# A two-layer encoder step: top-k by a bit search, the indexer's work in the projection stage, and mixer keys prepared between the first heads

## The chip, the core and the metric

The kernel runs on one core of a Trainium2 chip. The metric is the device time of one execution in microseconds. Engines are named as in the profile: PE is TensorE (PEld its weight loads), DVE VectorE, ACT ScalarE, POOL GpSimd, SP SyncE, which issues most DMAs. The clock of TensorE is either 1.2 or 2.4 GHz; the profile shows what was granted as a share of the upper level.

## What is computed

1024 prompt frames and 64 sample frames pass through two layers. The second layer's mixer chooses keys for each query; this is the part at issue:

```python
def indexer_scores(qi, wi, ki):
    s = jnp.einsum('bqhd,bsd->bqhs', qi, ki)
    return jnp.einsum('bqhs,bqh->bqs', relu(s), wi) * (IDX_DIM ** -0.5 * IDX_HEADS ** -0.5)

# prompt: 128 queries a block; a key is visible if its 64-frame chunk is not after the query's
sc = where(key_chunk <= q_chunk, indexer_scores(qi, wi, ki), -inf)
_, idx = top_k(sc, 256)          # sample: 320 keys (256 cached + 64 own), the best 80
o = softmax(q . k[idx] * HEAD_DIM ** -0.5) . v[idx]      # 16 heads of 64, 4 key heads
y = o @ w_out;  x = layer_norm(ALPHA * x + y)
```

All of it is in float32.

## The kernel before

Tokens are tiled by 128: eight prompt tiles and one sample tile of 64 rows. A kernel of blocks that end in a barrier runs: layer 0's projection, mixer and MLP, then `block_c_in` (the projection of layer 1), `block_c_mixer`, and layer 1's output product and MLP. Products in float32 are made of three products of a high and a low half.

`block_c_in` multiplies the tokens by `c_w_in` in four chunks j of columns (indexer columns 324 wide, keys and values 512, queries 2 x 512), each over nine token tiles; TensorE rotates through PSUM banks 0 to 3, and VectorE applies rope and empties a bank. A `Stream` brings the weights in quarters of a chunk: SP loads a raw piece into one of two buffers (`load`: piece n waits until piece n-2 has been split), ACT writes the high half into one of `W_SLOTS` = 5 slots (`split_hi`: waits until the slot's last piece was used by the last token tile), DVE the low half (`split_lo`). `early` pieces are in place before. Beside chunk j = 1, TensorE turns the indexer's keys (`beside`) and makes the indexer's products of the first three ranked tiles (`ITEMS_AT`); ACT applies relu and DVE adds the head (`Ranking.mix`).

The ranking: each round takes the eight largest of a row (`find`, MAX8) and overwrites them (`mark`, MATCH_REPLACE8); 32 rounds give 256 keys, ten the sample's 80. What was taken becomes the mask (`close`). Rounds of ranks 0 and 1 run beside chunks 2 and 3, the others in the mixer, dealt out over the heads by `spread`.

`block_c_mixer` takes the tiles in the order 0, 1, sample, 7, 6, 5, 4, 3, 2; this text calls the places p0 to p8, and heads x = 0 to 143, sixteen in each. Their keys number 128, 256, 320, 1024, 896, 768, 640, 512 and 384. Tiles 0 and 1 see at most 256 keys and need no ranking; ranks m = 0 to 6 are p2 to p8. A head is: products on TensorE (`scores`, L2034, L2035), DVE adds the mask and takes the row's bound (L1921), ACT's exponential (L1850), TensorE's transposes (L1985), ACT's copies (L1812), TensorE's product with the values (L2058). TensorE and ACT run one or two heads ahead (`deep`: two, where a head needs one bank). Ahead of the heads, the prologue (L2062 to L2082 on TensorE) splits and turns the keys of all eleven slots of 128 (`k_high` on ACT, low half on POOL, L1797), the first queries, and the indexer's keys again; the indexer's products of ranks 3 to 6 run between the heads (`items_at`), as do `queries` of the next tile (four groups of four transposes). Each engine works in program order.

Of the kernel before, what the change touches and what calls it, by code (L numbers as in the profile page):

```python
# [127 lines left out]
class Room:  # L128
# [5 lines left out]
    def take(self, name, shape, dtype=F32):  # L134
        size = 4 * int(np.prod(shape[1:]))
# [9 lines left out]
def encoder(nc, aps):  # L145


    with ExitStack() as ctx:
# [41 lines left out]
        early_1 = EarlyPieces(nc, ctx, "out1_", [top_at - piece, top_at + 4 * IDX_WIDTH[0]], aps["c_w_out"], 0, COLS)  # L190
# [27 lines left out]
class Stream:  # L218
# [4 lines left out]
    def __init__(self, nc, c, tag, room, w, chunks, done, early=(), early_arrived=None):  # L223
# [6 lines left out]
        self.hi = room.take("w_hi", [P, W_SLOTS, QUARTER, COLS], F32R)  # L230
        self.lo = room.take("w_lo", [P, W_SLOTS, QUARTER, COLS], F32R)
# [20 lines left out]
    def split_hi(self, act, n):  # L252
# [5 lines left out]
        if n >= W_SLOTS:  # L258
            j, q = divmod(n - W_SLOTS, 4)
# [4 lines left out]
        act.copy(self.hi[:, n % W_SLOTS, :, 0:w], self.raw_piece(n)).then_inc(self.hi_made, 1)  # L264

    def split_lo(self, dve, n):
        w = self.chunks[n // 4][1]
        dve.wait_ge(self.hi_made, n + 1)
        dve.tensor_tensor(self.lo[:, n % W_SLOTS, :, 0:w], self.raw_piece(n),
                          self.hi[:, n % W_SLOTS, :, 0:w], ALU.subtract).then_inc(self.lo_made, 1)  # L270

    def next_pieces(self, j):

        return range(4 * j + W_SLOTS, min(4 * j + 4 + W_SLOTS, self.n))

    def product(self, pe, out, t, j, xt_hi, xt_lo):
# [3 lines left out]
        for q in range(4):  # L280
# [3 lines left out]
            s = n % W_SLOTS  # L284
# [8 lines left out]
        mm.then_inc(self.done, 1)  # L293
# [1033 lines left out]
class Ranking:  # L1327

    def __init__(self, nc, c, tag, first, idx, top8, wi, rel, where):
        self.first, self.idx, self.top8, self.wi, self.rel, self.where = first, idx, top8, wi, rel, where
        s = lambda what: c(nc.semaphore(tag + what))
        self.i_done, self.relu_done, self.mixed = s("idx_product_done"), s("relu_done"), s("idx_head_added")
        self.chain = s("ranking_steps")
        self.steps = 0
        self.last = {}

    def count(self, m, i):

# [828 lines left out]
```

## Time and profile before

| | |
|---|---|
| runs, us | 2790.41, 2792.15, 2799.64; median 2792.15 |
| span of the profiled execution | 2790.9 us, clock 0.952 |
| busy PE, DVE, ACT, POOL | 2646.1 (95%), 1546.9 (55%), 922.8 (33%), 175.6 us (6%) |
| MAX8 and MATCH_REPLACE8 | 170.9 and 172.1 us, 202 each |
| projection of layer 1 | from 1205 us, last rope ends 1407.5 |
| mixer of layer 1 | from 1408 us, heads from 1439.0 to about 1878 |

The span and the runs agree to 0.1%. Shares of the whole span say little here, since each stage has another bound; the mixer and the projection ahead of it are read by windows and instruction by instruction. A line of an engine in the timeline is start, duration, engine, source line, operation, tiles, and in brackets how long the engine had been idle and for whom it waited. The places' bounds in the windows are the starts of the first L1921 of each tile.

### The profile page before, as it was taken

Reading aid. Unit: us, or ns where it says so; the run is one execution under the profiler, and the core shown is the slowest. Engines: PE = TensorE matmul, PEld = TensorE weight load, DVE = VectorE, ACT = ScalarE, POOL = GpSimd, SP = SyncE. Lnnn points to the kernel's source line nnn. Section 1 sums busy time; section 2 is a strip of 40 time slices with the busy share of each in tenths; the row PEclk is TensorE's granted clock in tenths of the full one; section 3 lists DMA queues with packets and bytes.
Section 4 is the critical chain, followed back from the end, with each engine's and each line's share of the span. In section 5 each row is a group of like instructions: output and inputs, shape, how many; then the busy total and the mean of one; then the engine's idle time right before and its main releaser. Section 6 shows DMA issues by size and latency. Waiting matters only on the chain. (4 is left out here: it accounts for less than half of the span.)

```text
span 2790.9 us, 36346 instructions
## 1 busy us (share of the span) xinstructions
PE 2646.1 (95%) x14198; PEld 2323.7 (83%) x14198; DVE 1546.9 (55%) x2793; ACT 922.8 (33%) x1762; POOL 175.6 (6%) x168
## 2 busy tenths in 40 slices
PE   7999999999999999979969988899999999999996
PEld 6778789989899999868757777887898999999895
DVE  2445363444444444566889799963634444444535
ACT  3207343323222222322044555562532222223231
POOL 0300040000000000300020000000400000000003
PEclk9999999999999999989965898899999999999998
DMA  4110311101010101131100000003110101011011
GB/s 136 46 41 1 115 49 45 61 30 60 30 60 30 60 30 45 61 94 31 44 8 1 1 1 1 1 30 121 59 46 31 60 30 59 31 42 48 30 46 65
DMA packets 81279, 124.25 MB, mean 45 GB/s; under 512 B 6224, under 2 KB 54736, under 8 KB 81168
## 3 DMA queue, kind: packets, MB, share of 16 engines
q1 hardware_dynamic: 81168, 122.74, 13.4%
q8 instruction: 74, 1.21, 0.2%
q14 instruction: 37, 0.30, 0.0%
HBM read 110.98 MB, written 11.75 MB: 44 GB/s over the span
## 5 line engine op out<-in xcount | busy, mean ns | idle before, releaser
L1213 PE MATMUL psum<-xt_hi,layer_w_hi 128*128 128x384 f32 (+1 forms) x1536 | 505.5, 329 | 3.2 <-DVE xt_lo L847 3.2
L1215 PE MATMUL psum<-xt_hi,layer_w_lo 128*128 128x384 f32 (+1 forms) x1536 | 505.0, 329 | 0.0
L1214 PE MATMUL psum<-xt_lo,layer_w_hi 128*128 128x384 f32 (+1 forms) x1536 | 504.9, 329 | 0.0
L1128 DVE TENSOR_TENSOR act<-psum,act 128x512 f32<-128x512 f32 x540 | 366.2, 689 | 233.6 <-PE psum L1251 230.7
L1249 PE MATMUL psum<-layer_w_hi,layer_h_split 128*128 128x512 f32 x1024 | 400.0, 391 | 2.8 <-DVE layer_h_split L1116 1.6
L1250 PE MATMUL psum<-layer_w_lo,layer_h_split 128*128 128x512 f32 x1024 | 399.3, 390 | 0.0
L1251 PE MATMUL psum<-layer_w_hi,layer_h_split 128*128 128x512 f32 x1024 | 399.1, 390 | 0.0
L1116 DVE TENSOR_TENSOR layer_h_split<-layer_h_raw,layer_h_split 128x384 fp32r<-128x384 f32 (+1 forms) x192 | 98.4, 512 | 352.8 <-ACT layer_h_split L1029 352.8
L1213 PEld LDWEIGHTS psum<-xt_hi,layer_w_hi 128*128 128x128 f32 x1536 | 288.3, 188 | 4.7 <-DVE xt_lo L847 3.5
L1214 PEld LDWEIGHTS psum<-xt_lo,layer_w_hi 128*128 128x128 f32 x1536 | 288.4, 188 | 1.3
L1215 PEld LDWEIGHTS psum<-xt_hi,layer_w_lo 128*128 128x128 f32 x1536 | 288.4, 188 | 0.0
L1004 ACT CAST layer_w_hi<-layer_w_raw 128x2048 fp32r<-128x2048 f32 x30 | 57.2, 1907 | 595.1 <-PE psum L1253 595.1
L1249 PEld LDWEIGHTS psum<-layer_w_hi,layer_h_split 128*128 128x128 f32 x1024 | 192.2, 188 | 43.9 <-issue 2.4
L1025 ACT ACTIVATE layer_h_raw<-psum 128x384 f32<-128x384 f32 (+1 forms) x192 | 90.8, 473 | 413.5 <-PE psum L1215 409.7
L1251 PEld LDWEIGHTS psum<-layer_w_hi,layer_h_split 128*128 128x128 f32 x1024 | 192.2, 188 | 40.7
L1250 PEld LDWEIGHTS psum<-layer_w_lo,layer_h_split 128*128 128x128 f32 x1024 | 192.4, 188 | 39.0
L2058 PE MATMUL psum<-c_v,c_mix_probs_T 128*128 128x64 f32 (+2 forms) x1248 | 182.3, 297 | 0.0
L2058 PEld LDWEIGHTS psum<-c_v,c_mix_probs_T 128*128 128x128 f32 (+2 forms) x1248 | 170.8, 213 | 5.0 <-issue 2.0
L1394 DVE MATCH_REPLACE8 c_idx_scores<-c_top,c_idx_scores 128x1024 f32<-128x1024 f32 (+6 forms) x202 | 172.1, 856 | 0.0
L1388 DVE MAX8 c_top<-c_idx_scores 128x8 f32<-128x1024 f32 (+6 forms) x202 | 170.9, 866 | 2.1 <-PEq L1443 0.3
L1985 PE MATMUL psum<-ident,c_mix_probs 128*128 128x128 f32 (+2 forms) x624 | 110.0, 309 | 38.1 <-ACT c_mix_probs L1850 35.5
L1850 ACT ACTIVATE c_mix_probs<-c_mix_scores,c_mix_minus_max 128x128 f32<-128x128 f32 (+8 forms) x144 | 108.6, 754 | 86.0 <-DVE c_mix_minus_max L1921 85.7
(215 smaller groups left out, 4067.5 us busy)
## 6 DMA issues: line engine op xcount, KB each, us to landing
layer_w_raw<-in_ff_w SPq DMA_DIRECT2D x64, 1024.0 KB, 6.3
ab_in_w_raw<-in_ab_w_in SPq DMA_DIRECT2D x12, 512.0 KB, 4.5
c_in_w_raw<-in_c_w_in SPq DMA_DIRECT2D x12, 512.0 KB, 3.9
ab_in_xt_raw<-in_xT SPq DMA_DIRECT2D x8, 512.0 KB, 4.2
layer_resid<-in_x SPq DMA_DIRECT2D x16, 256.0 KB, 2.8
x_scratch<-act SPq DMA_DIRECT2D x8, 512.0 KB, 2.6
layer_resid<-x_scratch SPq DMA_DIRECT2D x16, 256.0 KB, 2.7
out_y_prompt<-act SPq DMA_DIRECT2D x8, 512.0 KB, 2.6
```

What stands on the lines that cost most here:

```text
L1128: dve.tensor_tensor(acc, banks[4 + g % 4][0:r], acc, ALU.add).then_inc(y_read, 1)
L1213: pe.matmul(out, w1_hi[:, k, w], xt_hi[:, k, a:b], start=(k == 0), stop=False)
L1214: pe.matmul(out, w1_hi[:, k, w], xt_lo[:, k, a:b], start=False, stop=False)
L1215: mm = pe.matmul(out, w1_lo[:, k, w], xt_hi[:, k, a:b], start=False, stop=(k == KT - 1))
L1249: pe.matmul(out, h_hi(hb, f, a, b), high, start=(n == 0), stop=False)
L1250: pe.matmul(out, h_hi(hb, f, a, b), low, start=False, stop=False)
L1251: mm = pe.matmul(out, h_lo(hb, f, a, b), high, start=False, stop=end)
L1388: self.step(m, dve.max(self.eight(m), self.scored(m)))
L1394: self.step(m, dve.match_replace(self.scored(m), self.eight(m), self.scored(m), TAKEN))
L1850: act.activation(E[0:r, x % 2, 0:nk], S[0:r, x % 2, 0:nk], ACT.Exp, bias=nm[0:r, p % 2, h:h + 1], scale=-1.0, accum_out=rs[0:r, p % 2, h:h ...
L1985: mm = pe.transpose(out if unit is ident else out.bitcast(F32R), src, unit[0:r, 0:r])
L2058: mm = pe.matmul(banks[6 + b][0:r, o:o + HD], pT[0:w, x % 2, kb, 0:r], vc[0:w, slot0(t) + kb, kv * HD:(kv + 1) * HD], start=(kb == 0), sto ...
```

## The change

It does four things.

1. Top-k by a search. `Search` holds for each row a threshold `edge` as bits of a float. One unit counts the row's scores at or above the threshold (`tensor_scalar` with `accum_out`); after the units of all tiles of a group, two small instructions set or clear the bit for all of them. 32 steps find each row's k-th largest score. Ranks 0 to 2 search together (96 units: 54 beside chunks 2 and 3, 6 ahead of the first head, 36 over heads 0 to 17), ranks 3 to 6 together (128 units over heads 28 to 65). `choose` then makes the mask in three parts, with ties resolved by a running count (heads 18 to 26 and 66 to 77).
2. The indexer's products of all seven ranks, 28 in place of 12, and the turns of seven tiles' indexer queries go into `block_c_in`: one product after each quarter of a token tile from the fourth tile of chunk 1 on, up to the first tile of chunk 2. They rotate through banks 4 to 7. Scores of ranks 3 to 6 lie where the indexer's queries were.
3. The weight stream of `block_c_in` has four slots in place of five.
4. In the mixer only key slot 0 is prepared ahead of the heads; the ten others between heads 1 and 32 (`TURN_AT`), split two heads earlier. The second early weight piece of the next block is loaded after p3 in place of p6.

```diff
+def chosen(m):
+    return TOPK if C_RANKED[m] < SAMPLE else TOPK_SAMPLE
+FIRST_RANKS, LAST_RANKS = range(0, 3), range(3, len(C_RANKED))
+BITS = 32
...
+class Search:
...
+    def unit(self, dve, ranks, u):
+        n = len(ranks)
+        step, m = u // n, ranks[u % n]
+        r, nk = rows(C_RANKED[m]), nkeys(C_RANKED[m])
+        if u % n == 0:
+            self.settle(dve)
+        else:
+            dve.wait_ge(self.chain, self.steps - 1)
+        self.step(dve.tensor_scalar(self.seen[0:r, u % n % 2, 0:nk], self.scored[m], self.edge_of(m), -float(chosen(m)), ALU.is_ge, ALU.add,
+                                    accum_out=self.counts[0:r, m:m + 1]))
+        if u % n < n - 1:
+            return
+        bit = BITS - 1 - step
+        cols = slice(ranks[0], ranks[-1] + 1)
+        self.settle(dve)
+        self.step(dve.tensor_scalar(self.miss[:, cols], self.counts[:, cols], 0.0, -1.0 if bit == BITS - 1 else float(1 << bit),
+                                    ALU.is_lt, ALU.mult))
+        self.settle(dve)
+        self.step(dve.scalar_tensor_tensor(out=self.edge[:, cols], in0=self.miss[:, cols], scalar=(1 << bit) >> 1,
+                                           in1=self.edge[:, cols], op0=ALU.bitwise_xor, op1=ALU.bitwise_xor))
...
+        self.settle(dve)
+        if part == 0:
+            self.step(dve.tensor_scalar(self.seen[0:r, 0, 0:nk], x, edge, -float(chosen(m)), ALU.is_gt, ALU.add, accum_out=spare))
+            self.step(dve.tensor_scalar(tied, x, edge, None, ALU.is_equal))
+        elif part == 1:
+            self.step(dve.tensor_tensor_scan(run, ones[0:r].to_broadcast([r, nk]), tied, spare, ALU.mult, ALU.add))
+        else:
+            self.step(dve.scalar_tensor_tensor(out=tied, in0=run, scalar=0.0, in1=tied, op0=ALU.is_le, op1=ALU.mult))
+            self.settle(dve)
+            self.step(dve.scalar_tensor_tensor(out=x, in0=x, scalar=edge, in1=tied, op0=ALU.is_gt, op1=ALU.add))
+            self.settle(dve)
+            self.step(dve.tensor_scalar(x, x, 1.0, -MASKED, ALU.subtract, ALU.mult))
...
 # block_c_in
+    TURN_HI, TURN_LO, TURN_Q, ITEMS = 3, 6, 8, 12
+    items_at = lambda x: [divmod(x - ITEMS, IDX_HEADS)] if ITEMS <= x < ITEMS + IDX_HEADS * NR else []
...
-        st = Stream(nc, c, tag, room, aps["c_w_in"], chunks, done, early.pieces, early.arrived)
+        st = Stream(nc, c, tag, room, aps["c_w_in"], chunks, done, early.pieces, early.arrived, slots=4)
...
 # ACT
+                for m, i in items_at(x):
                     ranking.relu(act, m, i)
+                if 0 <= x - 4 * (NT - 1) < 4:
+                    st.split_hi(act, 8 + x - 4 * (NT - 1))
...
 # DVE, at the last token tile of a chunk and after each tile
-                        for n in st.next_pieces(j):
+                        for q, n in enumerate(st.next_pieces(j)):
                             st.split_lo(dve, n)
+                            if j == 1:
+                                mixes(4 * t + q)
...
+                        if t < NT - 1:
+                            for x in range(4 * t, 4 * t + 4):
+                                mixes(x)
                     elif j >= 2:
-                        x = t + ROUND_TILES * (j - 2)
-                        if t < ROUND_TILES:
-                            ranking.take(dve, [0, 1] if x < rounds(0) - 8 else [1])
+                        n = len(FIRST_RANKS)
+                        for u in range(n * (g - 2 * NT), n * (g - 2 * NT + 1)):
+                            search.unit(dve, FIRST_RANKS, u)
...
 # block_c_mixer
+    spread(first_at, first_left - AHEAD, 0, 18)
+    FIRST_CHOSEN, LAST_CHOSEN = 18, HP * (FIRST + len(FIRST_RANKS)) - 14
+    spread(last_at, last_all, FIRST_CHOSEN + 10, LAST_CHOSEN)
+    SLOTS = [0, 1, NP_TILES, NP_TILES + 1, OWN] + list(range(2, NP_TILES))
+    LEAD = 2
+    TURN_AT = dict(zip([1, 3, 6, 8] + list(range(17, 17 + 3 * (NP_TILES - 2), 3)), SLOTS[1:]))
+    SPLIT_AT = {x - LEAD: sl for x, sl in TURN_AT.items()}
...
 # DVE in the mixer
             for x in range(HP * NT):
                 p, h = divmod(x, HP)
+                scores(x)
+                searches(x)
                 if h == 3 and p >= 1:
                     outputs(p - 1, 1)
                 if h == 11:
                     outputs(p, 0)
-                if h == HP - 1 and 2 <= p < NT - 1:
-                    ranking.close(dve, p - 1)
...
 # TensorE in the mixer
-            for sl in range(NS):
...
+            keys(0)
             for g in range(4):
                 queries(0, g)
...
+                    if x in TURN_AT:
+                        keys(SLOTS.index(TURN_AT[x]))
```

## Rows read from the trace of the kernel before

**Rows 1.** The answer on cores: span in us, mean granted clock.
```profile
core 0: 2790.9 us, clock 0.952
```

**Rows 2.** Windows by place p0 to p7: length, busy us (instructions) per engine, clock, DMA.
```profile
1439.00:1473.40 34.40, 21.18 (x95) 18.62 (x95) 34.33 (x76) 13.19 (x52) 2.38 (x1) 0.50 0.00 1
1473.40:1508.00 34.60, 30.63 (x133) 26.23 (x133) 34.05 (x75) 15.81 (x52) 2.39 (x1) 0.50 0.00 1
1508.00:1552.20 44.20, 44.03 (x209) 30.00 (x208) 34.81 (x74) 21.03 (x73) 3.12 (x2) 0.50 0.00 1
1552.20:1620.20 68.00, 63.30 (x462) 56.41 (x462) 58.91 (x96) 42.02 (x75) 3.14 (x2) 0.97 0.01 1
1620.20:1696.60 76.40, 65.53 (x453) 59.17 (x452) 75.31 (x138) 40.62 (x77) 3.11 (x2) 0.91 0.00 1
1696.60:1761.10 64.50, 55.27 (x391) 50.15 (x391) 63.99 (x139) 35.39 (x75) 3.14 (x2) 0.92 0.00 1
1761.10:1822.00 60.90, 53.80 (x320) 49.58 (x318) 53.29 (x140) 29.41 (x71) 2.39 (x1) 0.75 0.03 9
1822.00:1851.30 29.30, 29.26 (x226) 26.23 (x226) 28.34 (x85) 22.58 (x53) 2.41 (x1) 1.00 0.01 3
```

**Rows 3.** Timeline, full clock: score products of two heads; start us, us, engine, line, operation.
```profile
1566.29 0.48 PE L2034 MATMUL psum<-c_mix_k_hi_hi,c_mix_q_stacked 128*128 128x512 f32 x1
1569.89 0.48 PE L2034 MATMUL psum<-c_mix_k_hi_hi,c_mix_q_stacked 128*128 128x512 f32 x1
```

**Rows 4.** Timeline of VectorE in the projection: two rope starts, the end between.
```profile
1378.25 0.69 DVE L373 TENSOR_TENSOR c_in_rope_tmp<-psum,c_in_rope_table 128x512 f32<-128x512 f32 x1 [0.90 <-PE psum L290]
1380.25 1.22 DVE L1388 MAX8 c_top<-c_idx_scores 128x8 f32<-128x1024 f32 x1
1383.69 0.69 DVE L373 TENSOR_TENSOR c_in_rope_tmp<-psum,c_in_rope_table 128x512 f32<-128x512 f32 x1 [0.90 <-PE psum L290]
```

**Rows 5.** VectorE's groups by form in the mixer: busy us, mean ns, idle before.
```profile
L1921 DVE CUSTOM_DVE_ANT_0 c_mix_scores<-psum,c_idx_scores 128x1024 f32<-128x1024 f32 x16 | 19.4, 1215 | 13.2 <-PE psum L2035 7.6 <-issue 5.6
L1921 DVE CUSTOM_DVE_ANT_0 c_mix_scores<-psum,c_idx_scores 128x512 f32<-128x512 f32 x16 | 10.8, 673 | 0.0
L1374 DVE SCALAR_TENSOR_TENSOR c_idx_scores<-c_mix_relu,c_w_idx,c_idx_scores 128x512 f32<-128x512 f32 x3 | 2.2, 742 | 0.0
L1404 DVE TENSOR_SCALAR c_idx_scores<-c_idx_scores 128x1024 f32<-128x1024 f32 x1 | 0.7, 681 | 0.0
L1933 DVE TENSOR_TENSOR act<-psum,c_mix_rden 128x512 f32<-128x512 f32 x16 | 11.1, 692 | 2.5 <-PE psum L2058 2.0
```

**Rows 6.** Timeline: scores' pass of 1024 columns and the read-out behind it.
```profile
1571.10 1.22 DVE L1921 CUSTOM_DVE_ANT_0 c_mix_scores<-psum,c_idx_scores 128x1024 f32<-128x1024 f32 x1 [0.25 <-PE psum L2035]
1572.25 0.08 DVE L1921 DVE_READ_ACCUMULATOR2_ANT c_mix_minus_max<- 128x1 f32 x1
```

**Rows 7.** All lines of the span: a small VectorE instruction with dependent neighbours.
```profile
L331 DVE TENSOR_SCALAR layer_ln_var<-layer_ln_mv 128x1 f32<-128x1 f32 (+1 forms) x36 | 5.5, 153 | 1.3
```

**Rows 8.** Timeline of the mixer's prologue: low half, query turns and copies, first score.
```profile
1410.07 2.40 POOL L1791 TENSOR_TENSOR c_mix_q_split<-act,c_mix_q_split 128x1024 fp32r<-128x1024 f32 x1
1429.08 1.26 PE L1985 MATMUL psum<-ident_r,c_mix_q_split 128*128 128x128 f32 x8
1431.30 1.09 ACT L1812 CAST c_mix_q_stacked<-psum 128x512 fp32r<-128x512 f32 x2 [0.33 <-PE psum L1985]
1439.00 0.29 DVE L1921 CUSTOM_DVE_ANT_0 c_mix_scores<-psum,c_mix_early_mask 128x128 f32<-128x128 f32 x1 [0.92 <-PE psum L2035]
```

**Rows 9.** Timeline at the first chunk boundary: weight load, its split, the waiting product.
```profile
1242.53 8.32 SPq L249 DMA_DIRECT2D c_in_w_raw<-in_c_w_in  x4
1246.23 1.05 ACT L264 CAST c_in_w_hi<-c_in_w_raw 128x1024 fp32r<-128x1024 f32 x1 [4.04 <-DMA c_in_w_raw<-in_c_w_in]
1248.59 0.50 PE L288 MATMUL psum<-c_in_w_hi,xt_hi 128*128 128x512 f32 x1 [1.74 <-DVE c_in_w_lo L269]
```

**Rows 10.** Timeline: VectorE's last instruction of the projection stage.
```profile
1407.53 0.31 DVE L1404 TENSOR_SCALAR c_idx_scores<-c_idx_scores 64x320 f32<-64x320 f32 x1
```

More of the change, by code:

```diff
@@ L292, in product @@
                 mm.then_inc(self.used, 1)
-        mm.then_inc(self.done, 1)
+            if q == 3:
+                mm.then_inc(self.done, 1)
+            if after is not None:
+                after(q)
 class Norm:
@@ L1472, in block_c_in @@
         heads_of = lambda x, r: x[0:r].rearrange("p (h d) -> p h d", d=HD)
-        HI_BANKS, LO_BANKS, Q_BANKS = [4, 5, 6], [7, 4, 5], [6, 4, 5]
+        bank_of = lambda use: banks[place[use][0]]
         @block.sync
         def _(sp):
-            for n in range(W_SLOTS + 2):
+            for n in range(st.slots + 2):
                 st.load(sp, n)
@@ L1511, in _ @@
         def _(act):
-            for n in range(W_SLOTS):
+            for n in range(st.slots):
                 st.split_hi(act, n)
@@ L1548, in link, with mixes @@
                 dve.wait_ge(chain, links[0])
-            for n in range(W_SLOTS):
+            def mixes(x):
+                for m, i in items_at(x):
+                    if m == LAST_RANKS.start and i == 0:
+                        dve.wait_ge(qi_lo_made, NR)
+                    ranking.mix(dve, m, i)
+            for n in range(st.slots):
                 st.split_lo(dve, n)
+            search.begin(dve)
             dve.wait_ge(loaded, 96)
@@ new lines, in beside @@
+            def beside(x):
+                if x == TURN_HI:
+                    pe.wait_ge(ih_made, len(KEY_PARTS))
+                    turn_keys("hi", ih, hi_turned)
+                if x == TURN_LO:
+                    pe.wait_ge(il_made, len(KEY_PARTS))
+                    turn_keys("lo", il, lo_turned)
+                if TURN_Q <= x < TURN_Q + NR:
+                    m = x - TURN_Q
+                    r = rows(C_RANKED[m])
+                    pe.wait_ge(qi_lo_made, m + 1)
+                    free(("q", m))
+                    for h in range(IDX_HEADS):
+                        mm = turn(bank_of(("q", m)), h * P, qi_tok[0:r, m % 2, h].rearrange("p two d -> p (two d)"))
+                    mm.then_inc(q_turned, 1)
+                for m, i in items_at(x):
+                    if i == 0:
+                        pe.wait_ge(q_copied, m + 1)
+                    if m == 0 and i == 0:
+                        pe.wait_ge(hi_copied, len(KEY_QUADS))
+                        pe.wait_ge(lo_copied, len(KEY_QUADS))
+                    free(("item", m, i))
+                    ranking.product(pe, [banks[b] for b in place["item", m, i]], qiS[:, m, i, 0:rows(C_RANKED[m])], m,
@@ L1694, in block_c_mixer @@
[L1694 to L1703 removed]
+    begun = len(FIRST_RANKS) * 2 * NT
@@ L2028, in scores @@
                 if h == 0:
-                    pe.wait_ge(copied, query_groups[p])
-                out = banks_of(("head", x))
+                    pe.wait_ge(copied, max(query_groups[p], *(key_groups[k0 // P + b] for b in range(blocks(t)))))
+                if before[x] is not None:
+                    pe.wait_ge(s_read, before[x] + 1)
+                out = [banks[b] for b in place[x]]
                 for c0 in range(0, nk, COLS):
```

505 lines of the change are left out of this document (209 added, 296 removed).

## Prediction

> **What bounds the kernel now.** I read the cores first [rows 1]: one core, mean granted clock 0.952, span 2790.9 us. The runs' median, 2792.15, lies 1.25 us above this span, so the sum is made on 2790.9 and 1.25 us are added at the end. Then the windows by place of the mixer [rows 2]. The reader is to see three regimes there. Before them, from 1408 to 1439.0, only keys and queries are prepared [rows 8]. In p0 and p1 VectorE is full (34.3 of 34.4, 34.1 of 34.6) and TensorE stays at clock 0.50. p2 is TensorE's, at clock 0.50 (44.0 of 44.2); p3 is nearly so (63.3 of 68.0, clock 0.97). In p4, p5 and p6 VectorE is the bound again (75.3 of 76.4, 64.0 of 64.5, 53.3 of 60.9 with the clock down to 0.75), and in p7 TensorE (29.26 of 29.3). So the ranking on VectorE is on the path in p0, p1 and p4 to p6; taking it away frees only what TensorE leaves.
>
> TensorE's own floor comes from one head of 1024 keys at full clock: its products start at 1566.29, the next head's at 1569.89, so 3.6 us [rows 3], or 0.449 per block of 128 keys. p7 agrees: 29.3 us less 1.8 of query turns over 16 heads is 0.43 a block.
>
> In the projection stage TensorE is the bound: rope of a token tile takes VectorE 2.00 us (1378.25 to 1380.25), while the tiles come every 5.44 us and VectorE waits for them [rows 4]. One quarter of a tile is 1.36 us and one 512-column product 0.227.
>
> **Price of a search pass.** No counting pass stands in the trace, so it is bounded. The nearest row in form (one pass over a row, a result per partition read out after it) is the scores' line: 1215 ns at 1024 columns, 673 at 512, so 1.059 ns a column [rows 5]; the next instruction starts 1.15 us after it (1571.10 to 1572.25) [rows 6]. Below lies the plain TENSOR_SCALAR, 681 ns at 1024; above, SCALAR_TENSOR_TENSOR, 742 ns at 512, so 1.28 us at 1024 [rows 5]. I take 1.15 us: that row alone reads a result out per pass, as the counting pass does (its read-out, 0.08 us, stands at 1572.25). On this the Trainium skill (SBUF — State Buffer, "Who interferes with whom") excepts the form of tensor_scalar that also writes its accumulator from those that use both ports; by that the lower row would not be reachable, and with the lower row the sum would be that of the second case below.
>
> With 1.15 us at 1024 the others are 1.01 at 896, 0.88, 0.74, 0.61, 0.47 and 0.41 (320). After each round come two dependent small instructions, 153 ns plus 36 of gap each by line L331 [rows 7], and the last read-out, 0.1: 0.48. A round of the first three tiles is 2.57 + 0.48 = 3.05 us, one of the last four 2.70 + 0.48 = 3.18. Choosing a tile's keys after it is a counting pass, an equality, a scan, two SCALAR_TENSOR_TENSOR and a TENSOR_SCALAR: at 1024 columns 1.15 + 0.64 + 1.2 + 2.56 + 0.68 + 0.2 of waits, 6.4 us; 15.0 for the first three tiles, 16.5 for the last four. The scan has no row either; I price it between the scores' line and SCALAR_TENSOR_TENSOR. The Trainium skill (DVE: opcode table, instruction layouts, handler registers and perf-mode slots, "6. Datapath and trigger behaviour") says that the scan runs at half throughput; by that the sum would be 2 us higher, from the first three tiles.
>
> **Mixer, part by part.**
> Prologue: ten of eleven key slots leave it, and the indexer's keys. What stays is one slot, the first queries and their turns. Their low halves were done at 1412.47, the four query groups took from 1429.08 to 1432.39, and the first score came 0.92 us behind its product [rows 8]. So the first score moves from 1439.0 to 1412.5 + 3.3 + 0.9 = 1416.7: **-22.3**. Two search rounds put ahead of it (6.1 us from 1408) are hidden by this chain.
>
> p0: 32 units are 10.7 rounds, 32.5 us; scores 16 x 0.20 by the slope; outputs 0.9 (692 ns [rows 5] and a small reciprocal). Sum 36.6 against 34.4: +2.2.
> p1: 4 units 4.1, choosing 15.0, 14 units of the second search 11.1, scores 5.4, outputs 1.8: 37.4 against 34.6, +2.8. Keys turned between these heads (0.54 us of turns, twice, and two copies of about 0.6 on ScalarE, every third head) fit beside: ScalarE has 13 to 16 us of 34 in these windows. If the cover is gone, each of the ten slots costs some 2 us.
> p2: 54 units, 13.5 rounds, 42.9; scores 6.5; outputs 1.8: 51.2 against 44.2, **+7.0**. What was TensorE's place becomes VectorE's.
> p3: VectorE 42.9 + 18.4 + 1.8 = 63.1; TensorE 57.4 + 1.8 of queries, and about 5 us while the clock is still low at its start. I take 66 against 68.0: -2.
> p4 to p6: only 6 units and the last choosing are left (VectorE under 40 us in p4), so TensorE bounds: 16 x 3.14 + 1.8 + 2 for heads that wait behind a long choosing instruction = 54 against 76.4; 44.9 against 64.5; 37.7 against 60.9. **-65.2**.
> p7 and p8 do not change. Mixer: -22.3 + 12.0 - 2 - 65.2 = -77.5.
>
> **Projection stage.** Four more tiles' indexer products: 2304 columns, two products each, four heads, 8.2 us at 0.227 per 512; 16 more query turns at 0.1, 1.6. All of it on TensorE's path: +9.8. A product of over 512 columns takes two of four banks, so the first one of a token tile waits for a relu, which waits for a mix that VectorE does after the tile's rope: about 1 us in each of three tiles, **+3** (0 to 8).
>
> Weights have four slots for five. Today the last quarter of a chunk alone depends on a load that can start only after a split: load at 1242.53, split at 1246.23, product at 1248.59 after 1.74 us of idle [rows 9]. Now the third quarter does too, 1.36 us earlier: +2 at the first boundary, +1.6 at the second by the same count. At the third, VectorE is inside a rope and a search round (5.05 us, near TensorE's 5.44), so the first low half comes 7.3 us after its slot is free, where 5.4 are covered: 1.9; the third quarter waits 3.4 more for its load, the fourth 0.5; today the boundary costs 1.0. +4.8. After such an idle the clock may stand low for a moment, as it did for a time in p6 (0.75): +2, an estimate. The stage's end: VectorE ran 2.3 us past TensorE (rope 2.00 and a closing 0.31 [rows 10]); now rope, a round and a lag of 0.6: 5.7, **+3.4**. Sum: 9.8 + 3 + 8.4 + 2 + 3.4 = +26.6. Earlier loads and stores on SyncE's queue keep their order, and the output stores still start behind the last weight load.
>
> **The sum:** -77.5 + 26.6 = -50.9, so a span of 2740 and a time of 2741 us.
>
> **The rivals.**
> Plain rate: the counting pass runs like the plain TENSOR_SCALAR. Then a round is 1.9 us, and TensorE's half clock takes over in p1 and p2 (30.6 and about 40 us [rows 2]): -13, -7, -11, -2 and -3 in the projection: 2705. For it: one source, one pass. Against it: the accumulated result.
> Dearer: units at the upper row, 1.28 at 1024: 0.13 x 3 or 4 a round, 20 us in p0 to p3, and some 15 us of deeper stalls between projection and mixer: 2776.
> Low clock: p3 is now paced by VectorE, so the clock may not rise there; it fell to 0.91 and 0.75 in p4 and p6, where TensorE had 86 and 88% [rows 2]. At half clock p3 costs 115 us instead of 66: 2790, no change. The Trainium skill (TensorE: Matmul & The Clock Gate, "HAM oscillation — how this bites in real kernels") tells of kernels whose clock falls again and again in pauses; that is this rival. Against it: p3 starts with TensorE full at half clock, as today, and then has 59 of 63 us.
> Slower: a counting pass takes twice the time per column, 2.2 us at 1024. A round grows by 2.37 to 2.44 us; 12 rounds of the first search and 30.5 of the second are on the path in p0 to p3, +103, and each of 18 projection tiles takes 7.4 us instead of 5.44, +35: 2879. It turns into a loss from 0.25 us more for each unit (212 units on the path, 51 us to lose). For it: no row of this instruction. Against it: the one-pass rows of the trace need 1.06 ns a column or less.
>
> **How the numbers follow.** Forecast 2741 (own range 2722 to 2766) 0.62; plain rate 0.10; dearer 0.12; low clock 0.06; slower 0.10. The range takes in the first three: 2704 to 2780. A measurement of this kernel can tell 0.3% (8 us) from no change; by that faster 0.84, same 0.06, slower 0.10.
>
> **What would show it.** Counting passes at 1024 columns near 1.2 us with a read-out row; first score about 9 us into the mixer; VectorE over 95% full in p0 to p3 and p2 near 51 us; p4 to p6 near 54, 45 and 38 us with TensorE full at clock 1.0; three boundary stalls of 3 to 6 us in the projection, waiting for low halves. Wrong if rounds take 4 us, if p3 shows clock 0.5, or if the projection stage grows by more than 40 us.

## The result, and the profile after

The changed kernel took 2777.28 us (median of six runs, 2774.27 to 2780.33) beside 2791.28 for the kernel before: 0.9949 times, 95% interval 0.9936 to 0.9963. In a second comparison it took 2774.36 beside 2792.35, 0.9934 (0.9911 to 0.9958). So it is faster by 14 to 18 us, where 51 were forecast. The direction was right, the size was not; the time lies within the stated range, at its slow end, close to the "dearer" rival's 2776, but, as shown below, mostly not for that rival's reason. One of the four executions of run e5 below took 3732.56 us at a mean clock of 0.643; its ratio is that of the other three.

The answer on cores of the changed kernel, to hold against [rows 1]:

```profile
core 0: 2778.6 us, clock 0.957
```

Its windows by place, p0 to p6 (length, busy us and instructions of PE, PEld, DVE, ACT, POOL, then clock and DMA), to hold against [rows 2]:

```profile
1451.79:1490.87 39.08, 26.63 (x130) 23.33 (x129) 38.18 (x119) 19.17 (x64) 7.46 (x5) 0.50 0.00 1
1490.87:1535.95 45.08, 32.97 (x177) 29.82 (x177) 43.87 (x106) 24.53 (x69) 11.02 (x7) 0.58 0.00 1
1535.95:1590.39 54.44, 41.51 (x206) 27.07 (x204) 53.10 (x174) 18.96 (x72) 3.65 (x2) 0.53 0.00 1
1590.39:1657.43 67.04, 62.67 (x444) 54.98 (x444) 65.27 (x170) 39.24 (x69) 2.42 (x1) 0.93 0.03 9
1657.43:1712.77 55.34, 53.07 (x413) 48.92 (x413) 41.92 (x83) 35.24 (x68) 2.40 (x1) 1.00 0.01 1
1712.77:1761.78 49.01, 46.25 (x375) 43.73 (x374) 17.07 (x37) 31.94 (x69) 2.39 (x1) 1.00 0.00 1
1761.78:1805.81 44.03, 40.63 (x323) 37.78 (x322) 14.94 (x37) 28.54 (x69) 2.38 (x1) 1.00 0.00 1
```

VectorE is full in p0 to p3, as forecast, but each of the first three windows is longer than forecast. In p4 to p6 it is off the path (42 of 55, 17 of 49, 15 of 44 us) and the clock is 1.00; still TensorE, which should be full there, is busy for 53.1, 46.3 and 40.6 us only. The ledger of the profiled span (2778.6 for 2790.9, 12.3 less), with every term of the sum; the projection is TensorE's time from its first product (1205.33, 1206.98) to its last, and p8 ends where VectorE's pass over the last head's scores starts:

| stretch | before | after | difference | forecast |
|---|---|---|---|---|
| projection, TensorE | 200.2 | 230.1 | +29.9 | +23.2 |
| its tail and the prologue, to the first score | 33.5 | 14.8 | -18.7 | -18.9 |
| p0 | 34.4 | 39.1 | +4.7 | +2.2 |
| p1 | 34.6 | 45.1 | +10.5 | +2.8 |
| p2 | 44.2 | 54.4 | +10.2 | +7.0 |
| p3 | 68.0 | 67.0 | -1.0 | -2 |
| p4, p5, p6 | 201.8 | 148.4 | -53.4 | -65.2 |
| p7, p8 | 50.4 | 50.7 | +0.3 | 0 |
| rest of the program | | | +5.2 | 0 |

Three lines carry 31.9 of the miss of 38.6 us: the projection (6.7), p0 to p2 (13.4) and p4 to p6 (11.8). The rest of the program (1.7 us ahead of the projection, 3.5 behind the mixer) is no more than what profiles differ by: e4 below, which runs the kernel before up to there, starts its projection at 1207.27 us, and in the second profile of the changed kernel the stretch behind the mixer took 917.7 us, against 918.5 before and 922.1 here. Over its heads the mixer wins 28.7 us, and the projection loses 29.9, so that these two nearly cancel, and what is left to win is the earlier first score.

VectorE's groups by form (busy us, mean ns) show what a pass costs and two rows that stand out:

```profile
L1428 DVE TENSOR_SCALAR_CACHE_REDUCE c_search_seen<-c_idx_scores,c_search_edge 128x1024 uint8<-128x1024 f32 x32 | 40.5, 1267 | 0.0
L1428 DVE TENSOR_SCALAR_CACHE_REDUCE c_search_seen<-c_q_idx,c_search_edge 128x768 uint8<-128x768 f32 x32 | 32.3, 1010 | 0.8
L1452 DVE TENSOR_TENSOR_SCAN c_mix_tied_so_far<-c_mix_one,c_search_spare,c_mix_tied 128x1024 f32<-128x1024 f32 x1 | 2.3, 2349 | 0.0
L1456 DVE SCALAR_TENSOR_TENSOR c_idx_scores<-c_idx_scores,c_search_edge,c_mix_tied 128x1024 f32<-128x1024 f32 x1 | 3.3, 3307 | 0.0
L1456 DVE SCALAR_TENSOR_TENSOR c_q_idx<-c_q_idx,c_search_edge,c_mix_tied 128x768 f32<-128x768 f32 x1 | 1.0, 1019 | 0.0
```

A counting pass of 1024 columns has 1267 ns, and the next begins 1.20 us after it (1493.61 to 1494.81 below), where 1.15 were taken. The scan takes twice what it was priced at, and the last choosing step takes 3307 ns at 1024 columns where 768 take 1019.

### The profile page after: what moved, and what is told of

Its sections match the earlier page's. It is cut to its first block and busy times, and to the rows that moved or that the text cites. A ratio compares the mean times of both kernels' runs of the same rounds, so it can differ in the third digit from the quotient of the medians.

```text
span 2778.6 us, 36306 instructions
## 1 busy us (share of the span) xinstructions
PE 2621.2 (94%) x14176; PEld 2301.5 (83%) x14176; DVE 1455.0 (52%) x2802; ACT 919.5 (33%) x1756; POOL 176.8 (6%) x168
## 3 DMA queue, kind: packets, MB, share of 16 engines
q1 hardware_dynamic: 81168, 122.74, 13.5%
## 5 line engine op out<-in xcount | busy, mean ns | idle before, releaser
L1143 DVE TENSOR_TENSOR act<-psum,act 128x512 f32<-128x512 f32 x540 | 366.2, 689 | 233.6 <-PE psum L1266 230.8
L1266 PEld LDWEIGHTS psum<-layer_w_hi,layer_h_split 128*128 128x128 f32 x1024 | 192.2, 188 | 40.6
L1265 PEld LDWEIGHTS psum<-layer_w_lo,layer_h_split 128*128 128x128 f32 x1024 | 192.4, 188 | 39.1
L2082 PE MATMUL psum<-c_v,c_mix_probs_T 128*128 128x64 f32 (+2 forms) x1248 | 171.8, 285 | 0.0
L2082 PEld LDWEIGHTS psum<-c_v,c_mix_probs_T 128*128 128x128 f32 (+2 forms) x1248 | 160.1, 202 | 4.9 <-issue 1.7
L351 POOL TENSOR_TENSOR layer_ln_rstd<-layer_ln_var,minus_half 128x1 f32<-128x1 f32 (+1 forms) x36 | 23.6, 655 | 1748.4 <-DVE layer_ln_var L346 1748.4
L300 PE MATMUL psum<-c_in_w_hi,xt_hi 128*128 128x512 f32 (+3 forms) x288 | 111.3, 386 | 15.1 <-DVE c_in_w_lo L281 15.1
L2024 PE MATMUL psum<-ident,c_mix_probs 128*128 128x128 f32 (+2 forms) x624 | 102.0, 293 | 24.7 <-ACT c_mix_probs L1908 19.5
```

The source lines that it names most:

```text
L300: pe.matmul(out[0:b - a, 0:w], xt_hi[:, kk, a:b], self.hi[:, s, k, 0:w], start=first, stop=False)
L1143: dve.tensor_tensor(acc, banks[4 + g % 4][0:r], acc, ALU.add).then_inc(y_read, 1)
L1265: pe.matmul(out, h_hi(hb, f, a, b), low, start=False, stop=False)
L1266: mm = pe.matmul(out, h_lo(hb, f, a, b), high, start=False, stop=end)
L2024: mm = pe.transpose(out if unit is ident else out.bitcast(F32R), src, unit[0:r, 0:r])
L2082: mm = pe.matmul(banks[6 + b][0:r, o:o + HD], pT[0:w, x % 2, kb, 0:r], vc[0:w, slot0(t) + kb, kv * HD:(kv + 1) * HD], start=(kb == 0), sto ...
```

## The experiments

Each one changes the changed kernel, unless said otherwise, and its time stands beside that of the kernel before on the same chip. The changed kernel's 0.9949 and 0.9934 are to be held against these ratios.

**What paces p4 to p6.** TensorE's waits in p4 to p6 of the changed kernel (waiting line, whom for: us in total, times, longest):

```profile
PE psum L2024 <- ACT c_mix_probs_T L1872: 6.4, 12, 0.7
PE psum L2024 <- ACT c_mix_probs L1908: 1.8, 3, 0.8
```

The first line is twelve waits, four in each place: the four groups of query turns. The second is one wait in each place for an exponential. One of the twelve, in p5 (start, us, engine, line, operation, in brackets the idle time before):

```profile
1747.42 0.81 PE L2024 MATMUL psum<-ident,c_mix_probs 128*128 128x128 f32 x6
1748.11 0.86 ACT L1872 COPY c_mix_probs_T<-psum 128x512 f32<-128x512 f32 x2 [1.03 <-PE psum L2024]
1748.75 0.53 PE L2024 MATMUL psum<-ident_r,c_mix_q_split 128*128 128x128 f32 x4 [0.51 <-ACT c_mix_probs_T L1872]
1749.31 0.59 ACT L1872 CAST c_mix_q_stacked<-psum 128x512 fp32r<-128x512 f32 x1 [0.34 <-PE psum L2024]
```

The query turns at 1748.75 use one of the two banks in which the transposes of the probabilities lie, so TensorE waits for ScalarE's copy of these, with the values' product ready to go behind it. The head takes 3.81 us, its neighbours 2.70.

> In the changed kernel, p4 to p6 took 55.3, 49.0 and 44.0 us where TensorE alone was forecast at 54, 44.9 and 37.7; the heads with a group of query turns take 1.1 us more than their neighbours. Edit: the product with the values goes ahead of the query and key turns on TensorE, nothing else. Theory A (TensorE waits for ScalarE's copies, because query turns share two banks with the transposes of the probabilities): the waits vanish behind the values' product, p4 to p6 lose 2 to 3 us each, p3 and p7 about 1, the total falls 9 us (6 to 12) to about 2768. Theory B (the turns' own work on TensorE is what costs): every place within 0.5 us, total within 2 us of 2777.

```diff
                 transposes(x)
+                values(x - 1, ...)
                 queries(p + 1, ...) ; keys(...)
-                values(x - 1, ...)
```

Measured: 2782.34 us, 0.997 (0.9959 to 0.9982). p4, p5 and p6 took 57.1, 50.1 and 44.4 us, 0.4 to 1.8 more than without the edit. Neither theory said that. The same place in its trace:

```profile
1747.42 0.59 ACT L1872 CAST c_mix_q_stacked<-psum 128x512 fp32r<-128x512 f32 x1 [0.96 <-PE psum L2024]
1747.90 0.94 ACT L1908 ACTIVATE c_mix_probs<-c_mix_scores,c_mix_minus_max 128x768 f32<-128x768 f32 x1
1748.98 0.87 PE L2024 MATMUL psum<-ident,c_mix_probs 128*128 128x128 f32 x6 [0.88 <-ACT c_mix_probs L1908]
```

The wait did not vanish, it changed its name: now the query copy comes later on ScalarE, the next head's exponential stands behind it, and TensorE's transposes wait for that. ScalarE takes its instructions in program order, so the two orders have to be changed together; the next experiment does that.

> The run with the values' product ahead of the query turns lost time: TensorE no longer waits 0.51 us for the copies of the transposes, but 0.83 to 0.88 us for the next head's exponential, which stands behind the query group's copy on ScalarE. Edit: that order on TensorE, and on ScalarE the next exponential ahead of the copies of queries and keys. Theory A (ScalarE's order of copies and exponentials is what TensorE waits for in p4 to p6, only at another place): a head with a query group takes 3.2 to 3.4 us in p5 in place of 3.8, p4 to p6 lose 1.5 to 2.5 us each, the total 6 us to about 2771. Theory B (the turns' own work, 0.5 us a group on TensorE and 0.6 on ScalarE, sets the pace whatever the order): p5 at 49 us, total within 3 of 2777.

```diff
 # ScalarE
                 copy_probs(x)
+                next_exp(x)
                 q_high(p + 1) ; queries(p + 1, ...) ; copy_keys(...) ; k_high(...)
-                next_exp(x)
```

Measured: 2767.0 us, 0.9907 (0.9876 to 0.9938). p4 to p6 took 53.1, 45.0 and 39.6 us, 10.7 less than in the changed kernel, and a head with query turns 3.03 us. TensorE's waits in the same stretch that are left, in all:

```profile
PE psum L2025 <- ACT c_mix_probs L1908: 1.5, 2, 0.8
```

Theory A holds, and the gain is larger than it said (10 us for 6). The edit also takes the exponential out from behind the split of the next tile's queries (`q_high`): the head of p5 in which it stood fell from 3.53 to 2.69 us. These three lengths are the forecast's (54, 44.9, 37.7) within 2 us: TensorE's floor was read rightly, but the order of ScalarE's work keeps the changed kernel from reaching it. The kernel before has the wait for the copies too, thirteen times in p4 to p6, but there VectorE's ranking was the bound [rows 2]. Of its waits in that stretch:

```profile
PE psum L1985 <- ACT c_mix_probs_T L1812: 6.5, 13, 0.7
```

**What paces p0 to p3.**

> Edit: the second search's 128 units run over heads 28 to 77 in place of 28 to 66, its choosing from head 77 on, nothing else. Theory A (VectorE's passes pace p1, p2 and p3, and p4 has 13 us of VectorE to spare): p1 falls 3 us to 42, p2 from 54.4 to 44 to 46, p3 from 67.0 to 62 to 64, p4 rises 2 to 4, p5 stays; total -12 to -14, about 2764. Theory B (TensorE at half clock and the chain from head to head pace p2, VectorE being only just as long): p2 stays over 51, p3 over 65, total -4 or less.

```diff
-    FIRST_CHOSEN, LAST_CHOSEN = 18, HP * (FIRST + len(FIRST_RANKS)) - 14
+    FIRST_CHOSEN, LAST_CHOSEN = 18, HP * (FIRST + len(FIRST_RANKS)) - 3
```

Measured: 2763.15 us, 0.9901 (0.9881 to 0.9921). Windows of p1 to p4:

```profile
1490.96:1533.66 42.70, 33.13 (x170) 30.21 (x170) 40.52 (x97) 23.80 (x67) 10.75 (x6) 0.58 0.00 1
1533.66:1578.09 44.43, 40.56 (x205) 26.97 (x204) 43.39 (x142) 19.54 (x72) 3.65 (x2) 0.54 0.00 1
1578.09:1639.50 61.41, 60.00 (x442) 54.06 (x442) 55.43 (x142) 38.45 (x69) 2.42 (x1) 0.95 0.02 6
1639.50:1698.89 59.39, 54.79 (x428) 50.43 (x427) 53.83 (x129) 36.04 (x70) 2.40 (x1) 1.00 0.02 5
```

All four windows are theory A's (42, 44 to 46, 62 to 64, 2 to 4 more) within 0.7 us. So VectorE's passes are the pace, and every unit taken out of p1 to p3 gives back its time until TensorE's own 40 us in p2 or 60 in p3 come up.

> Edit: the second search is split in two, ranks 3 and 4 over heads 28 to 64 and ranks 5 and 6 over heads 64 to 104, each chosen just ahead of its tile; rank 2 is chosen at head 50 in place of 24; nothing else. Rounds get dearer (32 more pairs of small instructions, 15 us of VectorE), but they stand where VectorE was idle for 13, 32 and 29 us (p4 to p6). Theory A (VectorE paces p1 to p3): p1 45.1 to 35, p2 54.4 to 42 to 44 (then TensorE's at half clock), p3 67 to 60 to 62, p4 to p6 within 1.5 us each; total 25 us less, about 2752. Theory B (the late start's gain is already all there is, since TensorE at half clock is as long): like the later second search, p1 42, p2 44, p3 61, total no less than 2763.

The edit in short: two lists of units in place of one, and

```diff
+    MID_RANKS, END_RANKS = range(3, 5), range(5, len(C_RANKED))
+    spread(mid_at, BITS * len(MID_RANKS), 28, 64)
+    spread(end_at, BITS * len(END_RANKS), 64, 104)
+    CHOSEN_AT = [18, 21, 50, 64, 67, 106, 109]
```

Measured: 2767.93 us, 0.9913 (0.9888 to 0.9938); p1 and p4 at 42.0 and 61.3 us. Windows of p2 and p3:

```profile
1530.67:1571.33 40.66, 37.20 (x205) 25.06 (x204) 38.06 (x121) 19.68 (x72) 3.70 (x2) 0.63 0.00 1
1571.33:1639.42 68.09, 64.80 (x442) 58.64 (x442) 57.09 (x127) 38.68 (x69) 2.41 (x1) 0.88 0.02 5
```

p2 did as theory A said, but p1, p3 and p4 did not. In p3, heads 51 and 52 (counted by the starts of their scores' passes), in which rank 2 is now chosen, took 6.3 us each beside neighbours of 3.4 to 3.9. In p1, head 23, with rank 1's last choosing steps, took 6.4, and TensorE stood idle for 5.2 us behind it. So a head's share of VectorE counts, not the sum of a place.

**What slows the choosing in p1.** Rows of GpSimd and VectorE in p1 of the changed kernel, by time:

```profile
1492.67 1.28 POOL L1855 TENSOR_TENSOR c_mix_k_split_lo<-c_k,c_mix_k_split_hi 128x512 fp32r<-128x512 f32 x1 [20.43 <-ACT c_mix_k_split_hi L1886]
1493.61 1.27 DVE L1428 TENSOR_SCALAR_CACHE_REDUCE c_search_seen<-c_idx_scores,c_search_edge 128x1024 uint8<-128x1024 f32 x1
1494.81 1.13 DVE L1428 TENSOR_SCALAR_CACHE_REDUCE c_search_seen<-c_idx_scores,c_search_edge 128x896 uint8<-128x896 f32 x1
...
1507.31 2.97 POOL L1848 TENSOR_TENSOR c_mix_q_split<-act,c_mix_q_split 64x1024 fp32r<-64x1024 f32 x1 [4.46 <-ACT c_mix_q_split L1879]
1508.05 3.31 DVE L1456 SCALAR_TENSOR_TENSOR c_idx_scores<-c_idx_scores,c_search_edge,c_mix_tied 128x1024 f32<-128x1024 f32 x1
1510.24 2.23 POOL L1855 TENSOR_TENSOR c_mix_k_split_lo<-c_k,c_mix_k_split_hi 128x512 fp32r<-128x512 f32 x1
1511.40 1.63 DVE L1458 TENSOR_SCALAR c_idx_scores<-c_idx_scores 128x1024 f32<-128x1024 f32 x1
```

Two counting passes beside a GpSimd subtraction keep their length, and GpSimd keeps its own. The last choosing step and the mask's TENSOR_SCALAR beside GpSimd don't, and GpSimd takes 2.97 and 2.23 us for what takes 2.4 and 1.28 elsewhere.

> In p1 the last choosing step took 3.31 us at 1024 columns and 2.04 at 896, and the mask's TENSOR_SCALAR 1.63, while GpSimd's low halves that ran in the same microseconds took 2.97, 2.23 and 1.81 in place of 2.4 and 1.28. Edit: the key turns from head 17 on come one head later and the query split one head later, nothing else, so that GpSimd's work falls beside other steps. Theory A (the two engines slow each other there): the steps take about 1.4, 1.25 and 0.7 us, GpSimd's 2.4 and 1.28, and p1 falls 3 to 4.5 us to about 41. Theory B (the step with two full operands in float32 is this slow by itself over 896 columns): the same durations, p1 within 1 us of 45.1.

```diff
-    ... range(17, 17 + 3 * (NP_TILES - 2), 3)
+    ... range(18, 18 + 3 * (NP_TILES - 2), 3)
-                if x % HP == 5:        # GpSimd q_low, ScalarE q_high
+                if x % HP == 6:
```

Measured: 2780.76 us, 0.9962 (0.9949 to 0.9975), p1 44.8 us. The same three pieces of work:

```profile
1506.39 1.28 DVE L1456 SCALAR_TENSOR_TENSOR c_idx_scores<-c_idx_scores,c_search_edge,c_mix_tied 128x1024 f32<-128x1024 f32 x1
1507.70 2.37 POOL L1848 TENSOR_TENSOR c_mix_q_split<-act,c_mix_q_split 64x1024 fp32r<-64x1024 f32 x1 [5.96 <-ACT c_mix_q_split L1879]
1507.71 2.91 DVE L1458 TENSOR_SCALAR c_idx_scores<-c_idx_scores 128x1024 f32<-128x1024 f32 x1
```

The step with two full operands takes 1.28 us once it stands alone (1.15 at 896), so theory B falls. But the GpSimd subtraction now meets the TENSOR_SCALAR behind it, which ends 0.55 us after GpSimd's 2.37: 2.91 us where 0.69 is its length. The conflict was moved by one instruction and nothing was won; in p3, which was 4 us longer, the query split now met a small instruction of the search (2.30 us for 0.17, its head 6.7 for 4.6).

> One part undone: all eleven key slots are split and turned ahead of the first head again, nothing between the heads; else the changed kernel. Theory A (the turns between the heads are hidden behind VectorE, but for GpSimd's splits that hold back VectorE's plain steps): first score about 20 us later, p0 to p2 give back 2 to 4 us, total +16 to +18, about 2794. Theory B (the turns cost TensorE and ScalarE time on the path, up to 2 us for each of ten slots): p0 to p2 give back 8 us or more, total +12 or less.

```diff
-    TURN_AT = dict(zip([1, 3, 6, 8] + ..., SLOTS[1:]))
+    TURN_AT = {}            # all eleven slots ahead of queries(0, g)
```

Measured: 2789.42 us, 0.9986 (0.9971 to 1.0002); 15 us more than the changed kernel beside it. The first score came 248.4 us after the projection's first rope against 230.8 in the changed kernel of the same comparison, so 17.7 later; p0 and p2 kept their lengths (38.9, 54.4) and p1 fell to 42.4. Theory A holds in kind: turning keys between the heads costs nothing that shows in p0 and p2, and 2.7 us in p1, where GpSimd's splits stood beside the choosing. The late keys alone are worth 15 of the 18 us by which the changed kernel is faster in this comparison.

**What the projection pays.** TensorE's waits there, one row of each kind, and all three at the third chunk boundary:

```profile
1251.61 0.80 PE L300 MATMUL psum<-c_in_w_hi,xt_hi 128*128 128x512 f32 x1 [3.97 <-DVE c_in_w_lo L281]
...
1293.11 0.47 PE L1390 MATMUL psum<-c_in_scratch_k_idx_hi_hi,in_scratch_q_idx_stacked 128*128 128x512 f32 x1 [1.35 <-ACT c_in_relu L1360]
...
1382.61 0.47 PE L300 MATMUL psum<-c_in_w_hi,xt_hi 128*128 128x512 f32 x1 [2.00 <-DVE c_in_w_lo L281]
1388.40 0.51 PE L300 MATMUL psum<-c_in_w_hi,xt_hi 128*128 128x512 f32 x1 [1.62 <-DVE c_in_w_lo L281]
1391.77 0.50 PE L300 MATMUL psum<-c_in_w_hi,xt_hi 128*128 128x512 f32 x1 [1.70 <-DVE c_in_w_lo L281]
```

> The kernel before with four weight slots in place of five in the projection of layer 1, nothing else. Theory A (the slots alone cost what the forecast said): TensorE's idle ahead of products that wait for low halves grows by 2 us at the first boundary, 1.6 at the second and 4.8 at the third; total +8. Theory B (the third boundary's stall in the changed kernel comes from VectorE being busy with rope and search rounds of 5.1 us): +2, +0.6 and +2 here, total +4 to +5.

```diff
-        st = Stream(nc, c, tag, room, aps["c_w_in"], chunks, done, early.pieces, early.arrived)
+        st = Stream(nc, c, tag, room, aps["c_w_in"], chunks, done, early.pieces, early.arrived, slots=4)
```

Measured: 2804.09 us, 1.0041 (1.0021 to 1.0061), about 11 us slower than the kernel before by the ratio. TensorE's projection took 209.8 us against 200.2. The waits at the first and third boundary, and the clock in the window behind the first:

```profile
1250.86 0.79 PE L289 MATMUL psum<-c_in_w_hi,xt_hi 128*128 128x512 f32 x1 [4.68 <-DVE c_in_w_lo L270]
...
1369.01 0.80 PE L289 MATMUL psum<-c_in_w_hi,xt_hi 128*128 128x512 f32 x1 [2.97 <-DVE c_in_w_lo L270]
```

```profile
1250.90:1260.00 9.10, 9.10 (x29) 7.27 (x30) 6.33 (x14) 2.38 (x5) 2.12 (x3) 0.71 0.39 115
```

The idle ahead of low halves grew by 6.8 us (2.9, 1.8, 2.0 at the three boundaries): at the first both theories had 2, at the second it is theory A's, at the third theory B's. The other 3 us fit the clock: behind the wait of 4.68 us it is 0.71 over 9.1 us, behind that of 2.97 us 0.82 over 9.0 us, where in the kernel before the wait of 1.74 us [rows 9] left it at 1.00. The changed kernel is like the experiment, behind its 3.97 us. The windows behind the first boundary of the kernel before and of the changed kernel:

```profile
1248.60:1260.00 11.40, 11.40 (x56) 9.46 (x57) 8.36 (x19) 4.45 (x10) 3.21 (x3) 1.00 0.33 92
```

```profile
1251.60:1260.00 8.40, 8.39 (x30) 6.75 (x31) 5.60 (x13) 3.54 (x9) 1.42 (x2) 0.63 0.42 125
```

> In the projection's chunk 1 of the changed kernel TensorE stands 0.9 to 1.35 us idle in five token tiles, in front of an indexer product whose banks wait for ScalarE's relu, which waits for VectorE's adding of an earlier head, done after the tile's rope. Edit: VectorE adds the first three heads of a tile ahead of that tile's rope in place of behind it, nothing else. Theory A (the ring relu - adding - rope holds TensorE): the five waits go, chunk 1 is 5 to 6 us shorter, first score 5 us earlier, total about 2772. Theory B (TensorE's own work and the clock after the chunk's boundary make up the stage's 30 us): the waits move to rope or banks, stage within 1.5 us.

```diff
+                    if j == 1 and t < NT - 1:
+                        for x in range(4 * t, 4 * t + 3):
+                            mixes(x)
                     dve.wait_ge(done, g + 1)      # then the tile's rope
...
-                            for x in range(4 * t, 4 * t + 4):
-                                mixes(x)
+                            mixes(4 * t + 3)
```

Measured: 2769.77 us, 0.9922 (0.9898 to 0.9946). No wait for a relu is left, and TensorE's projection took 222.4 us. Eight profiles with this stage as in the changed kernel have 227.3 to 230.6, mean 228.9; four with the edit 220.7 to 222.4, mean 221.4. So the ring of banks, relu, adding and rope costs 7.5 us, where the forecast had 3. Theory A.

**Together.**

> All edits at once: three searches (the first of ranks 3 and 4 from head 21), values' product and exponential first, the early adding in the projection, and key turns from head 18 with rank 1's choosing at head 24, so that GpSimd's splits and the plain TENSOR_SCALAR steps don't meet. If the parts add up: 25 (searches) + 6 (order) + 5 (adding) + 2 (GpSimd) = 38 us less than the changed kernel, about 2739. If TensorE at half clock bounds p0 to p2 once VectorE is freed, the order's and GpSimd's parts give nothing there: about 2745.

Measured: 2751.97 us, 0.9856 (0.9831 to 0.9881), 25 us less than the changed kernel, not 38: with e7's choosing at heads 50 to 52 and 64 to 69, p3 and p4 stayed at 63.8 and 58.5 us, and p1 was 46.2, with rank 1 chosen from head 24 and the next search begun at head 21.

> The changed kernel with the later second search (alone 14 us faster than it), the values' product and the exponential first (alone 10) and the early adding in the projection (alone 7 to 8). If they add up: 2745. If the later search fills VectorE in p4 (53.8 of 59.4 us) so that the order gains nothing there: about 2748, with p4 over 58.

Measured: 2741.39 us, 0.9809 (0.9773 to 0.9844), the fastest of all: 33 us less than the changed kernel beside it (2774.36). Its windows of p2 to p4:

```profile
1528.02:1572.44 44.42, 41.30 (x205) 27.82 (x204) 43.39 (x142) 20.07 (x74) 3.65 (x2) 0.50 0.00 1
1572.44:1631.15 58.71, 58.55 (x442) 53.31 (x442) 55.76 (x141) 38.67 (x69) 2.39 (x1) 0.96 0.02 6
1631.15:1685.76 54.61, 53.61 (x429) 50.28 (x427) 51.56 (x129) 36.04 (x70) 2.41 (x1) 1.00 0.02 6
```

The parts add up. p2 stays VectorE's (43.4 of 44.4); p3 and nearly p4 are TensorE's, and p5 and p6 took 45.2 and 39.6 us as with the order alone.

> As the kernel with all parts together, with the three searches dealt out so that no head gets more of VectorE than TensorE's head leaves: ranks 3 and 4 over heads 28 to 72, ranks 5 and 6 over 73 to 107, choosing from heads 18, 21, 34, 73, 88, 108 and 112. Theory A (in p3 and p4 single heads were held by long choosing steps, 6.3 us at heads 50 and 51): p1 38 to 40, p2 41 to 43, p3 60 to 62, p4 54 to 56; total about 2739. Theory B (freeing VectorE in p2 only moves TensorE's rise to full clock later into p3): p3 stays at 64 to 68, total 2748 or more.

Measured: 2749.35 us, 0.9843 (0.9806 to 0.9879). p1, p2 and p4 took 37.4, 45.2 and 56.6 us; p3 and p5:

```profile
1564.22:1622.77 58.55, 58.49 (x442) 53.76 (x442) 45.25 (x104) 38.16 (x69) 2.40 (x1) 0.96 0.02 6
1679.37:1730.89 51.52, 47.66 (x375) 45.08 (x374) 46.18 (x133) 32.32 (x69) 2.40 (x1) 0.97 0.00 1
```

p3 fell to TensorE's floor, so theory B's reason falls: the long choosing at heads 50 to 52 was what held p3 in e8, which has the same order of TensorE and ScalarE (63.8). The total is theory B's all the same, since p2 and p4 came out above theory A's and p5 lost what p3 won (51.5 against 45.2 in e9): there units and a choosing step fall into the same heads, and heads 87 to 91 took 3.3 to 4.8 us where most others took 2.6 to 3.1.

> The changed kernel itself, unaltered, beside the others on one chip: 2777, within 0.3%.

Measured: 2774.36 us, 0.9934 (0.9911 to 0.9958).

## Why the prediction was right in direction and wrong in size

**Where it held.** The first score came as worked out (-18.7 for -18.9). VectorE paces p0 to p2 as forecast, and the clock came up in p3 (0.93), so the low-clock rival fell. That p3 took 67.0 for 66 is in part luck: VectorE paces it (65.3 of 67.0, and e2, with fewer units there, took 61.4), and its dearer rounds took the place of what the forecast had put on TensorE. In p4 to p6 VectorE is off the path as forecast, and TensorE's floor was named rightly, as e5 reached it.

**p4 to p6, 11.8 us: the step that failed is "so TensorE bounds".** It took heads at 0.449 a block plus 1.8 us of query turns. The turns' work is 0.33 a group (3.03 less 2.70), but each group costs 1.1, since it shares a ring of two banks with the transposes, and ScalarE's copies and exponentials keep one order. The rows that were read do not show it: [rows 3] gave a head without query turns, and p7, the second reading of the floor, has no such wait (its heads need one bank and run two ahead). The trace of before does show it (6.5 us in thirteen waits of p4 to p6), behind VectorE's ranking. Which waits come up when VectorE's work goes was not asked for ScalarE's order.

**p0 to p2, 13.4 us: terms that were mis-sized.** Rounds: p2 less 8.3 for scores and outputs is 46.1 over 13.5 rounds, 3.42 against 3.18, +3.2; p0 less 4.1 is 35.0 over 10.7 rounds, 3.28 against 3.05, +2.5, of which 1.2 are GpSimd's (below); p1's 18 units by the same, +1. Each pass is 0.05 to 0.06 us longer than was taken, at 512 columns (0.67 for 0.61 from its start to the next) as at 1024 (1.20 for 1.15). The scans: 5.3 us for three, where 1.2 at 1024 gives 2.6, +2.7. By the Trainium skill (DVE: opcode table, instruction layouts, handler registers and perf-mode slots, "6. Datapath and trigger behaviour") a scan has half throughput; the trace agrees (2349 ns at 1024 against 1215 for the scores' line), and the row that was taken instead was the wrong neighbour. GpSimd: 3.31 for 1.28, 2.04 for 1.15 and 1.63 for 0.69, +3.9 in p1, and in p0 two of the small instructions behind a round's passes, 1.15 and 0.34 for 0.17, +1.2. The forecast hid the key splits beside VectorE and looked at TensorE and ScalarE for cover, not at what GpSimd's part does to VectorE's.

**The projection, 5.5 us by the mean of eight profiles (28.7 against 23.2): the item ring, 7.5 for 3.** One stall in each of three tiles was forecast; there are five. Of the three boundaries the first and the third stalled as forecast (3.97 us, and 5.3 in three waits), the second for 0.8 us only. Boundaries and clock were 10.4 in the forecast; what is left of 28.7 after 9.8 of work and 7.5 is 11.4, and four slots alone cost the kernel before 9.7. That the work itself is 9.8 was not tried by itself, and the kernel before has one profile of this stage.

**The dearer rival** gave the right time by the wrong path: it put 0.13 us on each unit (20 us in p0 to p3) and 15 us of stalls; the units took about 6 us of that in p0 to p2, the stalls a third, and the 11.8 in p4 to p6 were in no rival at all. A pass is neither at the plain rate (681 ns) nor at twice the rate per column (2.2 us), so the other two rivals fell with its 1.20.

## What to carry to other kernels

When an engine is freed, read the floor of the next one from a stretch that contains all its duties, and ask of each in-order engine which of its instructions stands behind a wait that used to be covered; moving one engine's order without its partner's only renames the wait (e1 against e5). Deal work out by what a single head leaves, not by the sum of a place (p3 of e8 against p3 of e10, and p5 of e10). That three searches dealt out well enough would beat one later search was not shown: e9, with one, stayed the fastest. Work that "fits beside" another engine's is hidden only if the two don't exclude each other: look at the lengths of instructions that overlap in time.

## What the runs showed of the hardware

GpSimd and VectorE delay each other in some forms only. Counting passes with their accumulated result (1.265 to 1.269 us in all 32 of 1024 columns) and the scores' pass did not change their length beside GpSimd. The forms that did: a SCALAR_TENSOR_TENSOR with two full operands (1.28 to 3.31 us) and one over 4 columns (0.17 to 2.30, in p3 of e3), a TENSOR_SCALAR over 1024 columns (0.69 to 2.91) and one over 3 columns, here in the prologue and in p0, which ends with GpSimd's subtraction (1.41 and 1.15 us where 0.17 is usual):

```profile
1445.14 2.37 POOL L1848 TENSOR_TENSOR c_mix_q_split<-act,c_mix_q_split 128x1024 fp32r<-128x1024 f32 x1
1446.12 1.41 DVE L1435 TENSOR_SCALAR c_search_miss<-c_search_counts 128x3 int32<-128x3 f32 x1
...
1468.07 2.39 POOL L1848 TENSOR_TENSOR c_mix_q_split<-act,c_mix_q_split 128x1024 fp32r<-128x1024 f32 x1 [2.19 <-ACT c_mix_q_split L1879]
1469.33 1.15 DVE L1435 TENSOR_SCALAR c_search_miss<-c_search_counts 128x3 int32<-128x3 f32 x1
```

The Trainium skill (SBUF — State Buffer, "Who interferes with whom") says that VectorE and GpSimd share a port pair, that whoever comes first keeps it for the whole instruction, and that tensor_scalar can take it, except in the form that writes out its accumulator. These rows agree, the exception too: in p1 the step of 3.31 us ends 1.08 us after the GpSimd subtraction that began before it; the forecast used that sentence for a price and not for what it says of neighbours.

A TensorE wait of 3.97 or 4.68 us at a chunk boundary was followed by a clock of 0.63 or 0.71 in the next 8 to 9 us, one of 2.97 us (e4, third boundary) by 0.82 over 9.0 us, the first of 2.00 us at the changed kernel's third boundary by 0.80 over 8.4 us with a wait of 1.62 us in them, and one of 1.74 us by 1.00. So TensorE was at its lower level, 1.2 GHz, for part of these windows. By an estimate from the two longest waits it loses some 3 us more there (8.4 us by 0.37, 9.1 by 0.29), so that such a wait costs more than one and a half times its length.
